# Attention heads in pairs on the halves of TensorE's array

**Profiler page.** The page is one execution under the profiler, slowest core; times in us unless marked ns, Lnnn a source line. Parts: engine busy times, 40 slices in busy tenths (PEclk is TensorE's granted clock), DMA queues, the critical chain, the costliest instruction groups (busy, mean ns, idle before and its releaser), DMA issues.

```text
span 1269.1 us, 15966 instructions
## 1 busy us (share of the span) xinstructions
PE 1197.7 (94%) x6391; PEld 894.5 (70%) x6391; DVE 686.8 (54%) x758; ACT 560.4 (44%) x637; POOL 52.6 (4%) x89
## 2 busy tenths in 40 slices
PE   5999898999998999979998999999999989999986
PEld 5989876888887998767863866736748548477351
DVE  4875635454545446369831856607758138485053
ACT  3762224434344457346712735506537037354041
POOL 7000000000000014200000000000000000000000
PEclk9999879999998999989999999999999999999999
DMA  9522317856564442119879999999999899998993
GB/s 314 174 100 67 100 33 272 291 185 186 178 196 136 154 146 88 62 54 363 303 292 421 422 418 420 381 402 420 418 389 416 332 422 420 419 409 326 414 417 135
DMA packets 116927, 352.08 MB, mean 277 GB/s; under 512 B 8096, under 2 KB 55216, under 8 KB 116848
## 3 DMA queue, kind: packets, MB, share of 16 engines
q1 hardware_dynamic: 115552, 347.11, 71.4%
q0 software_dynamic: 1296, 3.90, 1.0%
HBM read 349.93 MB, written 1.05 MB: 277 GB/s over the span
## 4 chain that ended last, share of the span: by engine, by line
PE 84%; DMA 6%; DVE 5%; ACT 2%; POOL 2%; issue 1%; POOLq 0%; DVEq 0%; SPq 0%; ACTq 0%
PE ps L528 19%; PE ps L529 18%; PE ps L530 18%; PE ps L1555 8%; PE ps L1576 6%; DMA arena_a<-in_o_moe_w_dram 3%; DMA arena_c<-in_o_moe_w_dram 2%; PE ps L1500 2%; PE ps L1537 2%; DVE all_lo L1726 1%; PE ps L1512 1%; PE ps L1427 1%; PE ps L1273 1%; POOL level L646 1%; DVE u_act L2137 1%
## 5 line engine op out<-in xcount | busy, mean ns | idle before, releaser
L1726 DVE TENSOR_TENSOR all_lo<-arena_c,all_hi 128x1408 fp32r<-128x1408 f32 (+1 forms) x120 | 170.8, 1450 | 220.9 <-ACT all_hi L778 220.7
L778 ACT ACTIVATE all_hi<-arena_c 128x1408 fp32r<-128x1408 f32 (+1 forms) x120 | 146.6, 1247 | 248.9 <-DMA arena_c<-in_o_moe_w_dram 197.2
L1726 DVE TENSOR_TENSOR all_lo<-arena_a,all_hi 128x1408 fp32r<-128x1408 f32 (+1 forms) x96 | 138.2, 1473 | 23.4 <-ACT all_hi L778 23.0
L528 PE MATMUL ps<-all_hi,xg_hi 128*128 128x512 f32 (+1 forms) x384 | 145.2, 378 | 2.9 <-ACT u_act L1020 2.9
L529 PE MATMUL ps<-all_lo,xg_hi 128*128 128x512 f32 (+1 forms) x384 | 144.4, 376 | 0.0
L530 PE MATMUL ps<-all_hi,xg_lo 128*128 128x512 f32 (+1 forms) x384 | 143.7, 374 | 0.0
L778 ACT ACTIVATE all_hi<-arena_a 128x1408 fp32r<-128x1408 f32 (+1 forms) x96 | 119.2, 1262 | 55.0 <-PE ps L530 35.4
L528 PE MATMUL ps<-all_hi,x_hi 128*128 128x512 f32 (+1 forms) x336 | 125.5, 373 | 1.9 <-ACT xn L865 1.7
L529 PE MATMUL ps<-all_lo,x_hi 128*128 128x512 f32 (+1 forms) x336 | 122.9, 366 | 0.0
L530 PE MATMUL ps<-all_hi,x_lo 128*128 128x512 f32 (+1 forms) x336 | 122.8, 365 | 0.0
L1719 DVE TENSOR_TENSOR all_lo<-arena_a,all_hi 128x2048 fp32r<-128x2048 f32 x40 | 91.5, 2290 | 46.9 <-ACT all_hi L771 46.9
(11 more groups left out here) (352 smaller groups left out, 1887.8 us busy)
## 6 DMA issues: line engine op xcount, KB each, us to landing
arena_c<-in_o_moe_w_dram SPq DMA_DIRECT2D x136, 704.0 KB, 9.2
arena_a<-in_o_moe_w_dram SPq DMA_DIRECT2D x120, 704.0 KB, 9.0
arena_c<-in_o_moe_w_dram SPq DMA_DIRECT2D x45, 1024.0 KB, 14.5
arena_a<-in_o_moe_w_dram SPq DMA_DIRECT2D x35, 1024.0 KB, 15.7
arena_c<-in_e_ffn_w_dram SPq DMA_DIRECT2D x36, 512.0 KB, 5.0
arena_a<-in_e_ffn_w_dram SPq DMA_DIRECT2D x30, 512.0 KB, 5.0
arena_a<-in_e_w_in_dram SPq DMA_DIRECT2D x24, 512.0 KB, 8.8
arena_a<-in_o_w_qkv_dram SPq DMA_DIRECT2D x12, 512.0 KB, 4.5
```

The source lines that it names most:

```text
L528: pe.matmul(o, a_hi, b_hi, start=first, stop=False)
L778: act.activation(unit(all_hi, st), in_ring(WHERE[v][0] + off, st.size), ACT.Copy).then_inc(hi_done, 1)
L1726: tt(unit(all_lo, st), in_ring(WHERE[v][0] + off, st.size), unit(all_hi, st).bitcast(F32), ALU.subtract).then_inc(lo_done, 1)
```

**Starting point.**

| what | before |
|---|---|
| median of three runs | 1270.3 us |
| the profiled execution | 1271.02 us |
| its span in the profile | 1269.1 us |
| TensorE matmul busy | 1197.7 us (94%) |
| VectorE busy | 686.8 us (54%) |
| ScalarE busy | 560.4 us (44%) |
| share of TensorE in the chain that ended last | 84% |
| first and last start of a score matmul | 452.6 and 511.9 us |
| mean granted TensorE clock | 0.979 of full speed |

**Task.**

```python
for qb in range(S // SB_BLOCK):
    kn = (qb + 1) * SB_BLOCK
    qi = q[:, :, qb * SB_BLOCK:kn]
    z = jnp.einsum('bhtd,bhsd->bhts', qi, k[:, :, :kn]) * scale
    mask = s_pos[None, :] < t_pos[:, None]
    log_keep = jnp.where(mask, jax.nn.log_sigmoid(-z), 0.0)
    after = lax.cumsum(log_keep, axis=3, reverse=True) - log_keep
    att = jnp.where(mask, jnp.exp(jax.nn.log_sigmoid(z) + after), 0.0)
    outs.append(jnp.einsum('bhts,bhsd->bhtd', att, v[:, :, :kn]))
return o @ w_out
```

**Patch.** The scores of two heads are issued as one group, their matmuls alternating between the two halves of the array's rows; the weighted values of two heads likewise alternate between the two halves of its columns. The scores have four PSUM banks in place of two, the sums two in place of three, and the V projection moves from bank 2 to bank 7. TensorE's turn p is: scores of pair p+1, V projections if any are left, sums of both heads of pair p, weighted values of pair p-1. The order of work on the other engines is kept.

```diff
-                act.activation(v_att[...], ps[:, 2, :]..., ACT.Copy).then_inc(act_evac, 1)
+                act.activation(v_att[...], ps[:, 7, :]..., ACT.Copy).then_inc(act_evac, 1)
...
+            def pair_scores(p):
+                if p >= 2:
+                    pe.wait_ge(w_ready, 2 * p - 2)
+                for b, (s, t) in enumerate(((0, 0), (1, 1), (0, 1))):
+                    for i in (2 * p, 2 * p + 1):
+                        rows = slice((i % 2) * SB_D, (i % 2 + 1) * SB_D)
+                        last = mm(ps[:, z_bank(i), b * P:(b + 1) * P], kT[rows, p, s * P:(s + 1) * P],
+                                  qT[rows, p, t * P:(t + 1) * P], start=True, stop=True)
+                        if b == 2:
+                            last.then_inc(z_done, 1)
...
             def sums_after(i):
                 pe.wait_ge(spm_ready, i + 1)
-                if i >= 3:
-                    pe.wait_ge(la_ready, i - 2)
-                o = ps[:, 3 + i % 3]
+                if i >= 2:
+                    pe.wait_ge(la_ready, i - 1)
+                o = ps[:, sum_bank(i)]
...
+            def pair_out(p):
+                pe.wait_ge(att_ready, 2 * p + 2)
...
+                if p >= 2:
+                    pe.wait_ge(oh_ready, p - 1)
+                for k in range(3):
+                    for i in (2 * p, 2 * p + 1):
+                        o = ps[(i % 2) * SB_D:(i % 2 + 1) * SB_D, 6 + p % 2]
...
+                            mm(o[:, P:2 * P], v_att[:, 1, vs], att[:, i % 2, P:2 * P], start=False, stop=True).then_inc(oh_done, 1)
...
-            scores(0)
-            scores(1)
-            for i in range(SB_H + 2):
...
-                if i + 2 < SB_H:
-                    scores(i + 2)
-                if i < SB_H:
-                    sums_after(i)
-                if i == SB_H:
-                    pe.wait_ge(la_ready, SB_H)
-                if i >= SB_H:
-
-                    c = i - SB_H
-                    pe.wait_ge(oh_ready, c + 1)
-                    out_rows(A_WO, ATT_OUT_BANKS, c)
-                if i >= 2:
-                    head_o(i - 2)
+            pair_scores(0)
+            for p in range(SB_H // 2):
+                if p + 1 < SB_H // 2:
+                    pair_scores(p + 1)
+                for i in (2 * p, 2 * p + 1):
+                    if i < N_QKV - N_QK:
+                        if i:
+                            pe.wait_ge(act_evac, 12 + N_QK + i)
+                        project_N(A_QKV + N_QK + i, 7)
                     sums_after(i)
+                if p:
+                    pair_out(p - 1)
+            pe.wait_ge(w_ready, SB_H)
+            for c in (0, 1):
+                pe.wait_ge(oh_ready, c + 1)
+                out_rows(A_WO, ATT_OUT_BANKS, c)
+            pair_out(SB_H // 2 - 1)
```

More of the change, by code:

```diff
@@ L80, in trunk @@
     SCAT_BANKS = (6, 7, 2, 6)
-    OUT_BANKS, ATT_OUT_BANKS = (0, 1, 4, 5), (2, 3, 4, 5)
+    OUT_BANKS, ATT_OUT_BANKS = (0, 1, 4, 5), (0, 1, 2, 3)
     def slot_of(i):
@@ L415, in trunk, with z_bank, sum_bank @@
         ps = ctx.enter_context(nc.psum_tensor("ps", [P, 8, 512], F32))
+        def z_bank(i):
+            return i % 4
+        def sum_bank(i):
+            return 4 + i % 2
         def two(b):
@@ L956, in log_part @@
                     act.wait_ge(w_ready, i - 1)
-                after(act.activation(lg[:, i % 2], ps[:, i % 2, 0:NZ], ACT.Abs))
+                after(act.activation(lg[:, i % 2], ps[:, z_bank(i), 0:NZ], ACT.Abs))
                 after(act.activation(lg[:, i % 2], lg[:, i % 2], ACT.Exp, scale=-1.0))
@@ L968, in evac_v @@
                 used(act, A_QKV + N_QK + j)
-                act.activation(v_att[:, :, j * CW:(j + 1) * CW], ps[:, 2, :].rearrange("p (t n) -> p t n", t=TILES),
+                act.activation(v_att[:, :, j * CW:(j + 1) * CW], ps[:, 7, :].rearrange("p (t n) -> p t n", t=TILES),
                                ACT.Copy).then_inc(act_evac, 1)
@@ L1419, in _ @@
             pe.wait_ge(act_evac, 12 + N_QK)
-            def scores(i):
-                rows = slice((i % 2) * SB_D, (i % 2 + 1) * SB_D)
-                if i >= 2:
-                    pe.wait_ge(w_ready, i - 1)
+            def pair_scores(p):
+                if p >= 2:
+                    pe.wait_ge(w_ready, 2 * p - 2)
                 for b, (s, t) in enumerate(((0, 0), (1, 1), (0, 1))):
-                    last = mm(ps[:, i % 2, b * P:(b + 1) * P], kT[rows, i // 2, s * P:(s + 1) * P],
-                              qT[rows, i // 2, t * P:(t + 1) * P], start=True, stop=True)
-                last.then_inc(z_done, 1)
+                    for i in (2 * p, 2 * p + 1):
[4 more added lines that the diff above has]
+                            last.then_inc(z_done, 1)
             def sums_after(i):
                 pe.wait_ge(spm_ready, i + 1)
-                if i >= 3:
-                    pe.wait_ge(la_ready, i - 2)
-                o = ps[:, 3 + i % 3]
+                if i >= 2:
+                    pe.wait_ge(la_ready, i - 1)
+                o = ps[:, sum_bank(i)]
                 mm(o[:, 0:2 * P], neg_after[:, :], sp_m[:, i % 2, 0:2 * P], start=True, stop=True)
@@ L1439, in sums_after @@
                 mm(o[:, 2 * P:NZ], neg_ones[:, :], sp_m[:, i % 2, P:2 * P], start=False, stop=True).then_inc(after_done, 1)
[L1441 to L1451, removed]
@@ L1453, in _ @@
-            scores(0)
-            scores(1)
-            for i in range(SB_H + 2):
[L1456 to L1460, removed]
-                if i + 2 < SB_H:
-                    scores(i + 2)
-                if i < SB_H:
-                    sums_after(i)
-                if i == SB_H:
-                    pe.wait_ge(la_ready, SB_H)
-                if i >= SB_H:
-                    c = i - SB_H
-                    pe.wait_ge(oh_ready, c + 1)
-                    out_rows(A_WO, ATT_OUT_BANKS, c)
-                if i >= 2:
-                    head_o(i - 2)
+            def pair_out(p):
+                pe.wait_ge(att_ready, 2 * p + 2)
+                pe.wait_ge(act_evac, 12 + N_QK + p // (CW // (2 * SB_D)) + 1)
+                if p == 1:
+                    pe.wait_ge(act_evac, 12 + N_QKV)
+                if p >= 2:
[3 more added lines that the diff above has]
+                        o = ps[(i % 2) * SB_D:(i % 2 + 1) * SB_D, 6 + p % 2]
+                        vs = slice(i * SB_D, (i + 1) * SB_D)
+                        if k == 0:
+                            mm(o[:, 0:P], v_att[:, 0, vs], att[:, i % 2, 0:P], start=True, stop=True)
+                        elif k == 1:
+                            mm(o[:, P:2 * P], v_att[:, 0, vs], att[:, i % 2, 2 * P:NZ], start=True, stop=False)
+                        else:
+                            mm(o[:, P:2 * P], v_att[:, 1, vs], att[:, i % 2, P:2 * P], start=False, stop=True).then_inc(oh_done, 1)
@@ L1972, in softplus @@
                     vec.wait_ge(att_exp, i - 1)
-                stt(sp_m[:, i % 2], ps[:, i % 2, 0:NZ], 0.0, lg[:, i % 2], ALU.max, ALU.add).then_inc(sp_ready, 1)
-                stt(w_log[:, i % 2], ps[:, i % 2, 0:NZ], 0.0, lg[:, i % 2], ALU.min, ALU.subtract).then_inc(w_ready, 1)
+                stt(sp_m[:, i % 2], ps[:, z_bank(i), 0:NZ], 0.0, lg[:, i % 2], ALU.max, ALU.add).then_inc(sp_ready, 1)
+                stt(w_log[:, i % 2], ps[:, z_bank(i), 0:NZ], 0.0, lg[:, i % 2], ALU.min, ALU.subtract).then_inc(w_ready, 1)
             def log_att(i):
@@ L1978, in log_att @@
                 vec.wait_ge(w_ready, i + 1)
-                tt(w_log[:, i % 2], w_log[:, i % 2], ps[:, 3 + i % 3, 0:NZ], ALU.add).then_inc(la_ready, 1)
+                tt(w_log[:, i % 2], w_log[:, i % 2], ps[:, sum_bank(i), 0:NZ], ALU.add).then_inc(la_ready, 1)
             def head_out(pr):
```

**Effect.** The kernel now needs 0.80% more time.

The kernel became slower: 1280.36 us, the median of four runs (1279.16 to 1282.19), against 1270.43 us (1269.26 to 1271.31). The ratio is 1.0080, with a 95% interval of 1.0063 to 1.0097, so about 10 us were lost.

A forecast was written before the change was run, and what follows sets the result against it. The prediction took a loop through several engines, 6.3 to 6.4 us a pair against TensorE's 5.48 before, as the attention's bound; +4.5, about 2 mostly returned, and 0.7 back gave about +5 us: 1275.2 us, range 1270.8 to 1281.0.

The forecast's parts named there:

- its sign: Whole kernel: predicted slower, chance 0.70; within 0.2% had 0.16 and faster 0.14.
- The loop and its price: Attention: exponential waits for the previous pair's values, which stand behind both heads' sums; about 6.3 to 6.4 us a pair.
- +5 us for the attention: Attention's total lengthening, passed through to the kernel because the experts wait for the attention's end.
- 4.5 were forecast: Attention's loop: five pairs lengthen by about 0.9 us each, +4.5 us.
- only 0.7 had been forecast to come back: End of the attention: the last two heads' values give back 0.7 us.
- The sum: Attention: +4.5, about 2 more mostly returned by faster scores, 0.7 given back: about +5 us; no clock term.
- the case that the two halves of the array do not overlap: Attention's pairs: loop some 0.4 us a pair longer, kernel about 1280 us; no separate chance given.
- The other side: Attention: loop breaks somewhere overlooked, TensorE stays the bound at 4 to 4.8 us a pair, about 1264 us; faster 0.14.

**Why the prediction was right in its sign and half of its size.**

**The main cause.** Grouping the heads in pairs made a loop out of work that used to hide under TensorE. The exponential of a head needs the att buffer that the pair before it still holds; that pair's weighted values were put behind the sums of both heads of the next pair; and those sums need the second of two exponentials. A pair then costs 6.28 us at full clock, where TensorE alone took 5.48 before, and TensorE's waits in the loop let its granted clock fall. Of the 10.4 us that the attention lost, 3.3 are the loop and 7.1 the clock. With the values moved ahead of the second head's sums, and all else as in the change, a pair costs 4.52 us and the kernel takes 1265.79 us, ratio 0.9944 to the kernel before. With two more att buffers from head 6 on and the order of the change, pairs come down to 4.3 to 5.1 us and the kernel is level with the one before (1.0002). Either break of the loop takes the loss away.

**The loop and its price: right.** The prediction priced a pair at 6.3 to 6.4 us by rows of the kernel before, and 6.28 us were measured. It added up +5 us for the attention; with TensorE's waits filled by matmuls of constants, which holds the clock, the attention was 3.3 us longer (94.18 against 90.88 us). Between the exponentials of heads 4 and 14 it then took 31.4 us against 26.5 before, 4.9 more for five pairs, where 4.5 were forecast. The way to the first of them took 1.3 us more (39.1 against 37.8), and what follows the second 2.9 us less (23.6 against 26.6), where only 0.7 had been forecast to come back.

**The step that failed: the clock.** The sum left the granted clock at the level of the kernel before. But the loop leaves TensorE waiting for 16.7 us in all ahead of the sums (0.3 before), and the clock of the stretch falls from 1.00 to 0.81, and three stretches of 3.0 to 3.5 us stand at half of full speed (0.50, 0.52 and 0.50), in which the sums and values that close the loop run; the head of the output projection stands at 0.57. Filling the waits with matmuls of constants brought the clock to 1.00 and the attention from 101.32 to 94.18 us: 7.1 us, more than the loop's own 3.3. The two make the 10.4 us that the attention lost. The measured 1280.36 us thus came near the top of the range, about twice as far from 1270.4 as the 1275.2 us forecast.

**A right number for a wrong reason.** The prediction put about 1280 us on the case that the two halves of the array do not overlap. They do: the scores' time on TensorE fell from 14.3 to 7.5 us. What the overlap won was won off the path: issued head after head in the same order, a pair also took 6.28 us at full clock, and the attention 101.47 us.

**The other side.** The prediction's way to a faster kernel was that the loop breaks and TensorE, at 4 to 4.8 us a pair, stays the bound. It did not happen in the change; when the values were moved ahead of the second head's sums, the pace was 4.52 us, near what that sentence named, and the kernel was 0.56% faster. But TensorE was not the bound there: it was busy 22.56 of 29.0 us, ScalarE 26.67.

**What to carry to other kernels.**

When work of one engine is grouped, write down for each buffer who frees it and what now stands ahead of that in the engine's queue; a loop through several engines that used to hide can become the pace, and the gain on the engine is then worth nothing. Price that loop by rows and compare it with the engine's own time per turn. If the loop is longer, ask also what the idle time does to the clock: here that cost twice what the loop did.

**What the runs showed of the hardware.**

The granted clock fell to half also with no long single wait just before it. With the change TensorE computed 6.26 of 10.6 us between 492.6 and 503.2 us, in pieces with waits of at most 1.5 us, and then stood at 0.52 of full speed until 506.7 us; the same came again behind 506.7 to 517.4 us (6.06 of 10.7 us). The first fall, to 0.50 from 489.1 us, stood behind a wait of 3.2 us. With the values moved ahead of the second head's sums TensorE computed 22.56 of 29.0 us, and the clock stayed at 1.00. The Trainium skill's page "TensorE: Matmul & The Clock Gate", in "Part 1: The HAM clock gate", says that the throttled state is the default and that activity releases it, and names two states, at half and at full clock. The traces agree, with stretches at 0.50 and at 0.98 to 1.00, and with 1.00 once matmuls of constants filled the waits.

Matmuls on the two halves overlap in part even when they are not alternated. The twelve passes of a pair's scores took 0.94 us when the two heads alternated and 1.26 us when they were issued head after head, both at full clock; in the kernel before, where other work stands between two heads, the six passes of one took 0.93 us.
